# Units 4 to 9 of the chunk inverses on two chains, with scan steps 0 and 1 and half of the attention's output projection between their stages

**Profiler page.** How to read it: one execution, slowest core, us unless ns; L and a number is a source line. 1 busy time by engine, 2 the same in 40 slices (tenths; PEclk the granted TensorE clock), 3 DMA queues, 4 the chain that set the end, 5 groups by cost and what they waited for, 6 DMA issues and landing times.

```text
span 1549.3 us, 31663 instructions
## 1 busy us (share of the span) xinstructions
PE 1463.5 (94%) x12798; PEld 1363.1 (88%) x12798; DVE 1018.0 (66%) x1923; ACT 613.4 (40%) x1220; POOL 94.4 (6%) x78
## 2 busy tenths in 40 slices
PE   7899999999999999999996677899999999999998
PEld 2899999999999999887785566899999999998886
DVE  4977777777465747552886776578877777753333
ACT  5522222221122533442556544454544444444223
POOL 0000000000000000020001003463000000000000
PEclk9999999999999999998997855899999999999999
DMA  9345444544344222211101110021122223222222
GB/s 345 106 140 154 142 151 149 155 141 152 95 136 145 74 67 68 56 54 56 42 1 63 45 38 10 26 66 56 55 68 83 81 82 94 77 74 69 82 68 95
DMA packets 174589, 141.70 MB, mean 91 GB/s; under 512 B 8464, under 2 KB 156437, under 8 KB 173461
## 3 DMA queue, kind: packets, MB, share of 16 engines
q1 hardware_dynamic: 151652, 117.63, 24.4%
q10 hardware_dynamic: 22833, 22.59, 4.7%
HBM read 136.75 MB, written 3.45 MB: 90 GB/s over the span
## 4 chain that ended last, share of the span: by engine, by line
PE 84%; DVE 10%; ACT 2%; issue 2%; SPq 1%; DMA 1%; DVEq 0%; ACTq 0%
PE ps L2321 15%; PE ps L2323 14%; PE ps L2322 14%; PE ps L2473 5%; PE ps L2471 5%; PE ps L2472 5%; PE ps L2541 3%; PE ps L2543 3%; PE ps L2542 3%; PE ps L2962 1%; PE ps L2751 1%; PE ps L2976 1%; PE ps L2772 1%; PE ps L2946 1%; PE ps L2862 1%
## 5 line engine op out<-in xcount | busy, mean ns | idle before, releaser
L2321 PE MATMUL ps<-h_hi,w_lo 128*128 128x320 f32 x1152 | 366.4, 318 | 12.3 <-DVE h_lo L1439 4.5
L2322 PE MATMUL ps<-h_lo,w_hi 128*128 128x320 f32 x1152 | 358.8, 311 | 0.0
L2323 PE MATMUL ps<-h_hi,w_hi 128*128 128x320 f32 x1152 | 358.7, 311 | 0.0
L1392 DVE TENSOR_TENSOR w_lo<-w_raw,w_hi 128x1024 fp32r<-128x1024 f32 x120 | 148.1, 1236 | 232.6 <-ACT w_hi L742 232.3
L2321 PEld LDWEIGHTS ps<-h_hi,w_lo 128*128 128x128 f32 x1152 | 219.0, 190 | 19.0 <-issue 8.1
L2322 PEld LDWEIGHTS ps<-h_lo,w_hi 128*128 128x128 f32 x1152 | 219.2, 190 | 0.8 <-issue 0.2
L2323 PEld LDWEIGHTS ps<-h_hi,w_hi 128*128 128x128 f32 x1152 | 218.8, 190 | 0.0
L742 ACT CAST w_hi<-w_raw 128x1024 fp32r<-128x1024 f32 x120 | 125.6, 1049 | 198.9 <-PE ps L2323 109.5
L1526 DVE SCALAR_TENSOR_TENSOR ada_acc<-ada_ffn,cond,ada_acc 128x256 f32<-128x256 f32 x392 | 161.8, 478 | 1.2
L2321 PE MATMUL ps<-act_hi,w_lo 128*128 128x320 f32 (+1 forms) x352 | 109.6, 311 | 2.1 <-DVE mods L1555 2.1
L2323 PE MATMUL ps<-act_hi,w_hi 128*128 128x320 f32 (+1 forms) x352 | 109.3, 310 | 0.0
(11 more groups left out here) (425 smaller groups left out, 2916.4 us busy)
## 6 DMA issues: line engine op xcount, KB each, us to landing
w_raw<-in_w_ffn_in SPq DMA_DIRECT2D x64, 512.0 KB, 3.9
w_raw<-in_w_ffn_out SPq DMA_DIRECT2D x44, 512.0 KB, 3.6
ada_ffn<-in_w_ada ACTq DMA_DIRECT2D x43, 512.0 KB, 4.1
w_raw<-in_w_in SPq DMA_DIRECT2D x28, 512.0 KB, 3.7
ada_ffn<-in_w_ffn_in SPq DMA_DIRECT2D x20, 512.0 KB, 3.7
ada_k<-in_w_ada SPq DMA_DIRECT2D x8, 1024.0 KB, 10.5
ada_ffn<-in_w_ada SPq DMA_DIRECT2D x13, 512.0 KB, 3.3
w_raw<-in_w_out SPq DMA_DIRECT2D x8, 512.0 KB, 3.4
```

The costliest lines, as they stand in the source:

```text
L1392: nc.vector.tensor_tensor(w_lo[at], w_raw[s][:], w_hi[at].bitcast(F32), ALU.subtract)\
L2321: nc.tensor.matmul(out, lo, xh, start=start, stop=False)
L2322: nc.tensor.matmul(out, hi, xl, start=False, stop=False)
L2323: return nc.tensor.matmul(out, hi, xh, start=False, stop=stop)
```

**Timings so far.**

- median of 3 executions: 1552.47 us (1545.46 to 1553.2)
- the profiled execution: 1551.22 us, its span 1549.3 us
- TensorE matmul busy: 1463.5 us (94%)
- TensorE weight load busy: 1363.1 us (88%)
- VectorE busy: 1018.0 us (66%)
- ScalarE busy: 613.4 us (40%)
- GpSimd busy: 94.4 us (6%)
- chain that ended last: TensorE 84%, VectorE 10%, ScalarE 2%, issue 2%

**Task.**

```python
def gated_delta_chunked(q, k, v, g, beta, s0):
    ...
    a_mat = jnp.where(strict, bc[..., :, None] * kk * decay, 0.0) + jnp.eye(CHUNK, dtype=jnp.float32)
    rhs = jnp.concatenate([bc[..., None] * vc, (bc * jnp.exp(gc))[..., None] * kc], axis=-1)
    sol = lax.linalg.triangular_solve(a_mat, rhs, left_side=True, lower=True, unit_diagonal=True)
    ...
    def step(state, inp):
        qg_n, kg_n, u0_n, w_n, qk_n, gl_n = inp
        u = u0_n - jnp.einsum('bhcd,bhde->bhce', w_n, state)
        o = jnp.einsum('bhcd,bhde->bhce', qg_n, state) + jnp.einsum('bhcs,bhse->bhce', qk_n, u)
        state = state * gl_n[..., None, None] + jnp.einsum('bhcd,bhce->bhde', kg_n, u)
        return state, o
...
    y = jnp.concatenate([o_a.reshape(bsz, length, A_V), o_b_att.reshape(bsz, length, B_V)], axis=-1) @ lp['w_out']
...
    x = x + mod[..., 5, :] * y
```

**Patch.** Units 0 to 3 keep a chain each; units 4 to 9 run in turn on chains 0 and 1. The last unit ends at stage 84 instead of stage 64. Scan step 0 starts at stage 33 instead of stage 53; step 1 runs from stage 41 on, between the stages of the inverses, and eight attention parts, in halves, from stage 58 on. The PSUM pairs that the first parts and their updates of x use become those of chains 2 and 3. After the inverses, steps 2 to 4 remain; step 2 has no parts between its rounds. The buffers `t_first` and `p_first` (those of chains 2 and 3) now serve the masked matrices of steps 0 and 1. The splitting of the first three tiles of `w_out` and the silu of z move to other stages. The functions `scan_oq`, `scan_decay` and `update_attention` are the same, defined earlier.

```diff
@@ -49,11 +49,18 @@
 OUT_ORDER = [0, 2, 3, 1, 4]
 OUT_EARLY = 3
 MAKE_STAGES = 20
-MAKE_START = [0, 4, 8, 13, 20, 24, 28, 33, 40, 44]
+MAKE_START = [0, 4, 8, 13, 20, 24, 40, 44, 60, 64]
 SUB = 32
-TWO_DONE, THREE_DONE, ZERO_DONE, ONE_DONE = [MAKE_START[u] + MAKE_STAGES for u in (6, 7, 8, 9)]
-FIRST_MASKS = list(range(ZERO_DONE + 1, ZERO_DONE + 5))
-ROUNDS = [(2 * NT + 3 - c) // 4 for c in range(4)]
+TWO_DONE, THREE_DONE, ZERO_DONE, ONE_DONE = [MAKE_START[u] + MAKE_STAGES for u in (2, 3, 8, 9)]
+FIRST_MASKS = list(range(ZERO_DONE + 1, ZERO_DONE + 4))
+NEXT = THREE_DONE + 8
+PARTS_AT = NEXT + 17
+ROUNDS = [4, 4, 1, 1]
+
+
+def chain_of(u):
+
+    return (u, 0) if u < 4 else (u % 2, u // 2 - 1)
 
 
 
...
@@ -458,7 +465,7 @@
                 for u in range(2 * NT):
                     k = at - MAKE_START[u]
                     if 0 <= k < MAKE_STAGES:
-                        yield k, u % 4, u // 4, MAKE_ORDER[u // 2], u % 2
+                        yield (k,) + chain_of(u) + (MAKE_ORDER[u // 2], u % 2)
 
         w_landed = [sem(f"w_landed{i}") for i in range(2)]
         w_hi_ready, w_lo_ready, tile_done = sem("w_hi_ready"), sem("w_lo_ready"), sem("tile_done")
...
@@ -1251,13 +1275,24 @@
                         act.wait_ge(kv_copied, 2 * NT + 2)
                         for b in range(4):
                             scan_kg(0, b)
-                    if c in (THREE_DONE + 2, THREE_DONE + 3):
-                        for i in range(2 * (c - THREE_DONE - 2), 2 * (c - THREE_DONE - 1)):
-                            nc.scalar.activation(z_t[:, i, :], z_t[:, i, :], ACT.Silu)
-                    if c == THREE_DONE + 3:
+                    if NEXT <= c < NEXT + 4:
+                        scan_kg(1, c - NEXT)
+                    if NEXT + 2 <= c < NEXT + 6:
+                        scan_oq(1, c - NEXT - 2)
+                    if NEXT + 3 <= c < NEXT + 7:
+                        scan_decay(1, c - NEXT - 3)
+                    if c in (NEXT + 12, NEXT + 13):
+                        for b in range(2):
+                            scan_kg(2, 2 * (c - NEXT - 12) + b)
+                    if c in (NEXT + 14, NEXT + 16):
+                        w_high(TILE_WOUT + (c - NEXT - 14) // 2, (c - NEXT - 14) // 2)
+                    if MAKE_START[9] + 4 <= c < MAKE_START[9] + 4 + HB:
+                        i = c - MAKE_START[9] - 4
+                        nc.scalar.activation(z_t[:, i, :], z_t[:, i, :], ACT.Silu)
+                    if c == MAKE_START[9] + 4 + HB:
                         load_power_table()
-                    if c == THREE_DONE + 8:
-                        w_high(TILE_WOUT, 0)
+                    if c == PARTS_AT + 18:
+                        w_high(TILE_WOUT + 2, 0)
                     if THREE_DONE + 4 <= c < THREE_DONE + 8:
                         scan_first(c - THREE_DONE - 4)
                     continue
...
@@ -2074,8 +2095,21 @@
                     if c == THREE_DONE + 2:
                         scan_u(0, 2)
                         scan_u(0, 3)
-                    if c == THREE_DONE + 8:
-                        w_low(TILE_WOUT, 0)
+                    if c in (NEXT, NEXT + 1):
+                        scan_out(0, 2 + c - NEXT)
+                    if NEXT + 1 <= c < NEXT + 5:
+                        scan_r(1, c - NEXT - 1)
+                    if NEXT + 6 <= c < NEXT + 10:
+                        scan_u(1, c - NEXT - 6)
+                    if NEXT + 10 <= c < NEXT + 14:
+                        scan_state(1, c - NEXT - 10)
+                        scan_out(1, c - NEXT - 10)
+                    if c in (NEXT + 15, NEXT + 17):
+                        w_low(TILE_WOUT + (c - NEXT - 15) // 2, (c - NEXT - 15) // 2)
+                    if c in range(PARTS_AT + 5, PARTS_AT + 21, 4):
+                        update_attention((c - PARTS_AT - 5) // 4)
+                    if c == PARTS_AT + 19:
+                        w_low(TILE_WOUT + 2, 0)
                     continue
                 pe0, bank = r * PE_T, 2 * c
                 if k == 2:
...
@@ -2158,32 +2184,21 @@
                 nc.vector.tensor_tensor(h_lo[0][:, :, t * P:(t + 1) * P], heads4(gated[p], P),
                                         h_hi[0][:, :, t * P:(t + 1) * P].bitcast(F32), ALU.subtract).then_inc(o_lo, 1)
 
-            for b in range(2, 4):
-                scan_out(0, b)
-            for s in range(1, NT):
+            for s in range(2, NT):
                 for b in range(4):
                     scan_r(s, b)
-                if s == 1:
-                    update_attention(0)
                 for b in range(4):
                     scan_u(s, b)
                 if s == NT - 1:
                     update_attention(4)
                     for p in range(OUT_EARLY):
                         o_mean(p)
-                if s == 1:
-                    w_low(TILE_WOUT + 1, 1)
-                if s == 2:
-                    w_low(TILE_WOUT + 2, 0)
                 if s == 3:
-                    update_attention(3)
                     w_low(TILE_WOUT + 3, 1)
                 for b in range(4):
                     if s < NT - 1:
                         scan_state(s, b)
                     scan_out(s, b)
-                if s in (1, 2):
-                    update_attention(s)
             o_norm(0)
             o_norm(1)
             for p in range(OUT_EARLY, NT):
...
@@ -2252,17 +2267,17 @@
             def mask_t(s, b):
 
                 t, g = tile_of(s, b // 2), b % 2
-                if s >= 2:
+                if s == 1 or s >= 3:
                     pool.wait_ge(c_pe[b], scan_at("pe", s - 1, b, "b"))
-                nc.gpsimd.tensor_tensor((t_one if s else t_first)[b][:], heads4(t_all[:, t, g, :], P),
+                nc.gpsimd.tensor_tensor((t_one if s > 1 else t_first)[b][:], heads4(t_all[:, t, g, :], P),
                                         over4(const(("tri_f", "tri_b")[b // 2])), ALU.mult).then_inc(c_pool[b], 1)
 
             def mask_p(s, b):
 
                 t, g = tile_of(s, b // 2), b % 2
-                if s >= 2:
+                if s == 1 or s >= 3:
                     pool.wait_ge(c_pe[b], scan_at("pe", s - 1, b, "c"))
-                nc.gpsimd.tensor_tensor((p_one if s else p_first)[b][:], heads4(p_all[:, t, g, :], P),
+                nc.gpsimd.tensor_tensor((p_one if s > 1 else p_first)[b][:], heads4(p_all[:, t, g, :], P),
                                         over4(const(("tri_f", "tri_b")[b // 2])), ALU.mult).then_inc(c_pool[b], 1)
 
             for k, c, r, t, g in make_schedule():
...
@@ -2285,7 +2300,15 @@
                         pool.wait_ge(t_dve[0], ROUNDS[0] * DVE_T)
                         pool.wait_ge(t_act[0], ROUNDS[0] * ACT_T)
                     if c in FIRST_MASKS:
-                        mask_t(1, FIRST_MASKS.index(c))
+                        mask_t(2, FIRST_MASKS.index(c))
+                    if c in (NEXT, NEXT + 1, NEXT + 2, NEXT + 4):
+                        b = min(c - NEXT, 3)
+                        if b >= 2:
+                            pool.wait_ge(t_dve[b - 2], 2 * DVE_T)
+                            pool.wait_ge(t_act[b - 2], 2 * ACT_T)
+                        mask_t(1, b)
+                    if NEXT + 5 <= c < NEXT + 9:
+                        mask_p(1, c - NEXT - 5)
                     continue
                 if k == 4:
                     pool.wait_ge(t_act[c], r * ACT_T + 4)
...
@@ -2982,7 +3008,7 @@
                 s = i % 2
                 for k in ks:
                     at = (k % 4) * PAIR + (m % 2) * P
-                    pair = m % 2 if i < 4 else m % 4 if m >= 4 else (m + 2) % 4
+                    pair = m % 2 + (2 if i < 2 else 0) if i < 4 else m % 4 if m >= 4 else (m + 2) % 4
                     w = (w_hi[s][:, at:at + P], w_lo[s][:, at:at + P])
                     for half in range(2) if only is None else (only,):
                         x = [half_of(h[k // 4][:, k % 4, :], half) for h in (h_hi, h_lo)]
...
@@ -2994,11 +3020,14 @@
                 m, k0 = c // 2, 4 + 2 * (c % 2)
                 if c % 2 == 0 and ks[0] == 0:
                     if m < 2:
-                        pe.wait_ge(t_dve[m], ROUNDS[m] * DVE_T)
-                        pe.wait_ge(t_act[m], ROUNDS[m] * ACT_T)
+                        for b in (2 * m, 2 * m + 1):
+                            pe.wait_ge(c_dve[b], scan_at("dve", 1, b, "o"))
+                    elif m in (4, 5):
+                        pe.wait_ge(t_dve[m - 4], ROUNDS[m - 4] * DVE_T)
+                        pe.wait_ge(t_act[m - 4], ROUNDS[m - 4] * ACT_T)
+                    else:
+                        pe.wait_ge(x_updated, X_ATT + m - 1)
                     pe.wait_ge(w_lo_ready, TILE_WOUT + m // 2 + 1)
-                    if m >= 2:
-                        pe.wait_ge(x_updated, X_ATT + m - 1)
                 ins = out_dense(m, [k0 + k for k in ks], m // 2, 4, KD - 1)
                 if c % 2 == 1 and ks[-1] == 1:
```

(51 more changed lines are left out.)

**Outcome.** The kernel now needs 1.0% more time.

The changed kernel takes 1566.45 us (median of 4 executions, 1562.86 to 1568.22), the kernel before 1551.56 us on the same chip; the ratio is 1.010 with a 95% interval of 1.0067 to 1.0134. On a second chip it was 1567.19 against 1547.11 us, ratio 1.0131 (1.0114 to 1.0148). The change makes the kernel about 1% slower. The profiled execution took 1565.49 us with a span of 1563.4 us, against 1549.3 us before, so the two traces differ by 14.1 us.

What follows compares the result with a forecast made beforehand. Bound first by the latency of the inverses, then by TensorE. Inverses ending 33 us later against 22 us saved lose 11 us; a higher clock returns 2 us, giving 1561 us, range 1541 to 1580.

Steps and rivals of the forecast that it cites:

- the main term: Whole stretch: inverses end 33 us later, against 22 us saved in the scan behind them, a loss of 11 us.
- A stage with two units costs 2.0 us, so the inverses end near 1027: From stage 33 on: 51 two-unit stages take 102 us, so the inverses end near 1027 instead of 994.
- Stage 33 comes at about 897: Start of the two-chain stretch, where scan step 0 now begins: expected at about 897 us.
- Of step 0, step 1 and the eight parts, half is hidden and 28 us are added: Between the inverses' stages: idle TensorE hides half of this work; 28 us added at a mixed clock.
- Behind the inverses 22 us are saved: After the inverses: step 1 (17.8 us) and three parts of step 2 (5.3 us) go, less perhaps 1 us.
- A clock held up by denser matmuls gives 2 us back: During the inverses: denser matmuls hold TensorE's clock up part of the time, returning 2 us of the loss.
- The way named to the other side: Clock stays 1.00, stages take 1.75 us (89 us), 20 us stay visible, inverses end at 1006; kernel 1542 us.
- the rival: Two chains, round start cut: each of 51 stages is simply slower; at most 4 us back, 1563 or more.

**Why the prediction was right.**

The forecast was 1561 us, slower by about 9 us, with a range of 1541 to 1580. Measured were 1566.45 us, 14.9 us slower, and on a second chip 1567.19 us, 20.1 us slower. The direction held, and so did the main term, the longer inverses against a shorter scan behind them. The start of the stretch, the share that is hidden, and the effect of the clock were off.

**Main cause.** Units 4 to 9 run on two chains instead of four, in one round more. With two chains alone and nothing put between them, the kernel took 1567.41 us where the kernel before took 1546.43. From stage 33 to the end of the inverses TensorE was busy 74.4 us (73.4 before) but idle 37.8 us (19.4 before), at nearly the same granted clock (0.60 and 0.59). With four chains, matmuls of the others fill the time in which one chain waits for its own results; with two, more of this time is empty, above all where a pair of units starts (11.1 and 9.8 us idle in two stretches of 18 and 19 us).

**A stage with two units costs 2.0 us, so the inverses end near 1027.** Held. With two chains alone, 20 stages from the products of unit 6 to those of unit 8 took 39.06 us and the 22 stages from there to the end 43.84 us, 1.95 and 1.99 us each. In the changed kernel the inverses ended at 1029.36.

**Stage 33 comes at about 897.** It came at 901.91 in the trace of the changed kernel and between 897.35 and 902.95 in six traces of other runs with the same starts of the units, so executions differ here by up to 5.6 us, and the forecast took the lower end. This is 4.9 us of the difference. Why they differ is open.

**Of step 0, step 1 and the eight parts, half is hidden and 28 us are added.** The sum was nearly right (127.5 us from step 0 to the end, less 51 x 2.0, is 25.5 us), its split was wrong, and that the two errors cancel was luck. Step 0, set down as 15 us, showed about 10 us: with two chains alone the stretch was 112.1 us, less 102. With six more parts in it, and step 1 still behind, the stretch was only 1 us longer, so nearly all of their time was hidden and not half. Step 1, which takes 12.5 us of full TensorE behind the inverses, made it 14.1 us longer, so nothing of it was hidden. The parts need no result of the inverses or of the scan, only a free pair of PSUM banks, and fill the gaps that come. Step 1 is itself a chain over three engines and brings about 12.7 us of ScalarE work (busy 56.0 instead of 43.3 us in the stretch), as much as ScalarE does in the 18 us of the first start with two chains alone (12.5 us). Where it met the starting units (924 to 947), ScalarE was busy 20.7 of 23 us and TensorE only 13.0; moved seven stages later, it found TensorE at clock 0.50 and nothing was gained (1569.95 us).

The forecast had described the inverses before the change by one stretch, 942 to 952, in which TensorE is busy 4.83 of 10 us. It is the emptiest one: in the four stretches of 10 us ahead of it TensorE was busy 7.0 to 8.7 us. There was less idle time to fill than this row suggests.

**Behind the inverses 22 us are saved (step 1 and three parts of step 2, less 1 us for a wait for VectorE).** It was 21.0 us: step 2 alone took 14.5 us where 13.5 were assumed.

**A clock held up by denser matmuls gives 2 us back.** Not seen in the time. The clock did rise over the inverses, from 0.59 before to 0.73 in the changed kernel. But with two chains and the parts it rose from 0.60 to 0.71, and the stretch was still 0.9 us longer than with two chains alone. The Trainium skill, page "TensorE: Matmul & The Clock Gate", section "What's actually happening", says that the gate follows how busy the engine has recently been. The trace agrees in one place: with the parts in it, the stretch from 962 to 972 was granted 1.00 with TensorE busy 9.86 of 10 us, where two chains alone had 0.50 and 7.81. In another place it does not: 20 us with TensorE busy all but 0.1 us stayed at 0.50 (last section). Behind 972 the kernel waits for a reload and for ScalarE, which a faster TensorE does not shorten.

The way named to the other side, a clock of 1.00, 1.75 us a stage and a kernel of 1542 us, did not come: even where the clock was 0.71 on average (two chains with parts), step 0 and 51 stages took 113.1 us.

By the medians, each against the kernel before on the same chip, two chains alone are 21.0 us slower, two chains with the parts 13.6 us, and the changed kernel 20.1 us: the parts give 7.4 us back and step 1 takes 6.5. The single traces give +16.7, -8.7 and +6.1 us (step 3 at 1029.80, 1046.50, 1037.77 and 1043.88), together 14.1 us; of the last term 4.6 us passed before step 0 began and belong to no term. They stem from different chips and one execution each, so the terms are known to a few us.

What stays open: how the idle time at the start of a round splits between the reload of the decays, the passes of ScalarE and the order of the queues. With two chains, leaving the reload and six of eight passes out for units 6 to 9 shortened the two rounds by 8.7 us in the trace, but the distance from the kernel before fell only from 21.0 to 17.8 us. This fits the rival as well, that at most 4 us hang on them.

**What to carry to other kernels.**

Chains that wait for their own results fill each other's gaps. Before some are taken away to make room for other work, count the idle time that the rest will show, at the start of a round above all. Into such gaps put work that waits for nothing (here parts of a dense product: TensorE was busy 9.0 us more in a stretch that grew by 1 us). A second dependent chain over the same in-order queues (here a scan step) lengthened the stretch by 14.1 us to save 12.8 us behind it. The best of the mixtures tried, two chains with the parts alone, was still 0.96% slower than four chains.

**What the runs showed of the hardware.**

The granted clock of TensorE differed between executions that had run the same matmuls up to there. With two chains alone, the stretch from 912 to 922 us was granted 1.00, after one at 0.58. With two chains and the reload and most of the ScalarE passes left out for the last four units, the same stretch was granted 0.50, although TensorE was busy 9.91 of 10 us in it and 10.00 of 10 us in the stretch before. These 20 us held matmuls of 32x32 tiles (360 of the records) and of 128x128 by 64 or 128 columns (61). A TensorE full of this mix did not by itself bring the higher clock. Two kernels with the same instructions up to there differed too: with the parts left out further on, the changed kernel was granted 0.50 from 912 to 922 with TensorE busy 9.91 us, after 0.83 in the 10 us ahead, where two executions of the whole changed kernel were granted 0.91 and 1.00. What decides it is open. The trace with the reload left out was 8.5 us behind at the products of unit 6, as much as the parts saved, so one trace of each kernel does not rank variants that lie within half a per cent.
